# Down-projection weights loaded as neighbouring rows per partition, with the expert hidden units stored in that order

### What is the reference?

```python
def swiglu(h, wg, wu, wd):
    return (jax.nn.silu(h @ wg) * (h @ wu)) @ wd

def moe_swiglu(x, w_router, w_gate, w_up, w_down):
    ...
    def expert_block(args):
        idx, e = args
        xb = t[idx]
        return swiglu(xb, w_gate[e], w_up[e], w_down[e])
    ...
```

### What was edited?

The down weights of an expert's chunk are loaded so that partition p holds the four neighbouring rows 4p to 4p+3 of the chunk, not rows p, 128+p, 256+p and 384+p; a 1 MiB half then has one run of 8 KB per partition where it had two of 4 KB. The dense layer keeps its order. To match, the three writes that put hidden units into SBUF go through `by_unit`: unit 4p+q is written to column 128q+p. Sources are read in their order, and neighbouring elements are written 128 elements apart, four at a time. The count and size of all instructions stay.

```diff
+        def by_unit(v):
+            return v.rearrange("s (q p) -> s p q", q=FT)
...
             def load_down(h, c, w, j, moe=False):
-                v = w.rearrange("(j q p) n -> j p q n", q=FT, p=P)[j]
+                order = "(j p q) n -> j p q n" if moe else "(j q p) n -> j p q n"
+                v = w.rearrange(order, q=FT, p=P)[j]
                 for i in range(2):
                     load(h + i, c + i, v[:, 2 * i:2 * i + 2, :], None, moe)
...
-                    nc.scalar.activation(gate_s, bank[GATE][:, :], ACT.Copy).then_inc(gate_read, 1)
+                    nc.scalar.activation(by_unit(gate_s), bank[GATE][:, :].rearrange("s (p q) -> s p q", q=FT),
+                                         ACT.Copy).then_inc(gate_read, 1)
...
-                    nc.scalar.activation(up_s, bank[UP][:, :], ACT.Copy).then_inc(up_copied, 1)
+                    nc.scalar.activation(by_unit(up_s), bank[UP][:, :].rearrange("s (p q) -> s p q", q=FT),
+                                         ACT.Copy).then_inc(up_copied, 1)
...
-                nc.vector.tensor_tensor(hid_b, bank[UP][:, :], sil_b, ALU.mult).then_inc(prod_done, 1)
+                nc.vector.tensor_tensor(by_unit(hid_b), bank[UP][:, :].rearrange("s (p q) -> s p q", q=FT),
+                                        sil_b.rearrange("s (p q) -> s p q", q=FT), ALU.mult).then_inc(prod_done, 1)
```

### What did one profiled run look like?

How to read it: one execution, slowest core, us unless ns; L and a number is a source line. 1 busy time by engine, 2 the same in 40 slices (tenths; PEclk the granted TensorE clock), 3 DMA queues, 4 the chain that set the end, 5 groups by cost and what they waited for, 6 DMA issues and landing times.

```text
span 1543.1 us, 17797 instructions
## 1 busy us (share of the span) xinstructions
PE 1410.9 (91%) x6797; PEld 1138.7 (74%) x6797; DVE 1180.4 (76%) x1026; ACT 986.4 (64%) x971; POOL 44.7 (3%) x53
## 2 busy tenths in 40 slices
PE   5997999999798869999999999999999999999984
PEld 5956788887795658777877777877777877777773
DVE  5475455555647668888888998898898998898886
ACT  5465443334435446787777777777777787778773
POOL 1040000000002010000000000000000000000000
PEclk9999999999899979999999999999999999999998
DMA  8604445554450625999999999999999999999991
GB/s 277 217 8 151 158 170 193 188 189 164 149 188 5 232 89 202 377 381 377 371 368 368 355 380 380 371 361 384 354 364 381 380 359 373 362 364 383 381 370 47
DMA packets 184040, 430.98 MB, mean 279 GB/s; under 512 B 6780, under 2 KB 9892, under 8 KB 183956
## 3 DMA queue, kind: packets, MB, share of 16 engines
q1 hardware_dynamic: 182996, 426.82, 76.0%
q0 software_dynamic: 960, 3.05, 0.7%
HBM read 428.53 MB, written 1.05 MB: 278 GB/s over the span
## 4 chain that ended last, share of the span: by engine, by line
PE 60%; DVE 24%; issue 8%; ACT 7%; DMA 1%; SPq 0%; DVEq 0%; ACTq 0%
PE bank L1535 17%; PE bank L1537 16%; PE bank L1536 16%; DVE w_lo L954 15%; ACT w_hi L575 5%; PE bank L1848 2%; PE bank L1849 2%; PE bank L1629 1%; PE bank L1894 1%; PE bank L1594 1%; PE bank L1828 1%; DVE arena L1423 1%; DVE at_hi L1416 1%; PE bank L1819 1%; DVE arena L1398 1%
## 5 line engine op out<-in xcount | busy, mean ns | idle before, releaser
L954 DVE TENSOR_TENSOR w_lo<-raw,w_hi 128x2048 fp32r<-128x2048 f32 (+1 forms) x401 | 902.7, 2276 | 204.9 <-ACT w_hi L575 169.7
L575 ACT ACTIVATE w_hi<-raw 128x2048 fp32r<-128x2048 f32 (+1 forms) x366 | 693.1, 1907 | 202.1 <-PE bank L1537 156.0
L1535 PE MATMUL bank<-w_hi,act_hi 128*128 128x512 f32 (+1 forms) x800 | 311.3, 389 | 4.9 <-DVE act_lo L1375 3.4
L1537 PE MATMUL bank<-w_hi,act_lo 128*128 128x512 f32 (+1 forms) x800 | 308.1, 385 | 0.0
L1536 PE MATMUL bank<-w_lo,act_hi 128*128 128x512 f32 (+1 forms) x800 | 308.0, 385 | 0.0
L1848 PE MATMUL bank<-w_hi,act_hi 128*128 128x512 f32 x448 | 182.5, 407 | 22.6 <-DVE w_lo L954 21.5
L1535 PEld LDWEIGHTS bank<-w_hi,act_hi 128*128 128x128 f32 x800 | 151.7, 190 | 35.9 <-DVE act_lo L1375 3.5
L1849 PE MATMUL bank<-w_lo,act_hi 128*128 128x512 f32 x448 | 175.5, 392 | 0.0
L1537 PEld LDWEIGHTS bank<-w_hi,act_lo 128*128 128x128 f32 x800 | 151.5, 189 | 30.5
L1536 PEld LDWEIGHTS bank<-w_lo,act_hi 128*128 128x128 f32 x800 | 151.8, 190 | 29.1
L1535 PE MATMUL bank<-w_hi,at_hi 128*128 128x512 f32 x336 | 134.1, 399 | 9.0 <-DVE w_lo L954 7.6
(11 more groups left out here) (216 smaller groups left out, 1420.7 us busy)
## 6 DMA issues: line engine op xcount, KB each, us to landing
raw<-in_moe_w_gate_dram SPq DMA_DIRECT2D x111, 1024.0 KB, 6.7
raw<-in_moe_w_up_dram SPq DMA_DIRECT2D x110, 1024.0 KB, 7.5
raw<-in_moe_w_down_dram SPq DMA_DIRECT2D x110, 1024.0 KB, 5.9
raw<-in_ffn_w_gate_dram SPq DMA_DIRECT2D x14, 1024.0 KB, 5.1
raw<-in_ffn_w_up_dram SPq DMA_DIRECT2D x14, 1024.0 KB, 5.2
raw<-in_ffn_w_down_dram SPq DMA_DIRECT2D x14, 1024.0 KB, 4.9
raw<-in_b_w_in_dram SPq DMA_DIRECT2D x10, 1024.0 KB, 5.1
raw<-in_a_w_out_dram SPq DMA_DIRECT2D x4, 1024.0 KB, 5.9
```

The costliest lines, as they stand in the source:

```text
L575: nc.scalar.activation(w_hi[:, ring, :, 0:width], src[:, :, 0:width], ACT.Copy).then_inc(cut_hi, 1)
L954: nc.vector.tensor_tensor(w_lo[:, ring, :, 0:width], raw_at(c, turns)[0][:, :, 0:width], w_hi[:, ring, :, 0:width].bitcast(F32), ALU.subtr ...
L1535: nc.tensor.matmul(o, l_hi, r_hi, start=start, stop=False)
L1537: return nc.tensor.matmul(o, l_lo, r_hi, start=False, stop=stop)
```

### What were the times without the change?

| | before |
|---|---|
| median of 3 runs | 1548.86 us |
| profiled execution, its own time | 1545.11 us |
| its span in the profile | 1543.1 us |
| TensorE matmul / VectorE / ScalarE busy | 1410.9 / 1180.4 / 986.4 us |
| 900 to 1100 us: TensorE / VectorE / ScalarE busy | 191.17 / 176.01 / 151.78 us |
| 900 to 1100 us: granted clock, DMA share, GB/s | 1.00, 1.00, 371 |
| 100 to 600 us: DMA share, GB/s | 0.44, 151 |
| experts' gate, up, down halves: median from issue to landing | 6.7, 7.5, 5.9 us |

### What was expected?

The prediction took a loop of engines, VectorE closest to filling it, as the experts' bound. Loads counted 0 us, ScalarE's growth mostly hidden, the product 28 x 0.4 = 11 us: 1560 us, range 1546 to 1571.

### Did it help?

Change in run time: +1.1%.

The changed kernel took 1564.20 us (median of 4 runs, 1558.09 to 1569.99), the kernel before 1548.76 us (median of 4, 1544.15 to 1549.23): ratio 1.0106, 95% interval 1.0063 to 1.0149, so it is slower by about 1%, and the interval stays clear of 1. The profiled execution took 1558.09 us with a span of 1556.1 us, against 1545.11 and 1543.1 before; the 13.0 us between the two spans is what the traces can explain. The interval of the ratio stands for 10 to 23 us, so the 2.4 us between 15.4 us in the median and 13.0 us in the spans are no difference that these runs show.

What follows compares the result with a forecast made beforehand.

Steps and rivals of the forecast that it cites:

- The loads wait for the engines' cuts, so longer runs are worth 0: Experts' stage: the load queue waits for VectorE every time, 697.9 us in all; 8 KB runs counted as 0 us.
- The way to a faster time: Experts' stage: DMA always busy, some ScalarE waits really for late landings, shortened by longer runs; about 1541 us, faster 0.10.
- The bound is a loop of engines, which VectorE comes closest to filling: Experts' stage: VectorE's 301 cuts, 679.1 us of 850, wait for ScalarE, whose cuts wait for TensorE to free a slot.
- A write that hops at every element is slower, by about half the rate: B product (L1423): writing 128 elements apart adds 0.53 us at half rate, 0 without penalty; likeliest near 0.4 us.
- The product's growth passes through 28 times in full: Product, once per pair of chunks between cuts without idle time ahead: growth reaches the end 28 times, 0 to 15 us.
- ScalarE's copies grow by at most 0.44 us and idle time hides most of it: ScalarE's copies (0.595 us, L893): at most 0.44 us more each, mostly hidden by 127.5 us of idle time.
- The sum: Whole kernel: likeliest penalty near 0.4 us per product, 28 x 0.4 = 11 us, giving 1560 us.

### Why was the prediction right, and where it was off?

The change made the kernel 15.4 us slower in the median (1548.76 to 1564.20 us), and the cause is the scattered writes of hidden units into SBUF: VectorE's product and ScalarE's copies of gate and up each take 0.42 to 0.52 us longer. With the three writes scattered and the loads left alone, the kernel took 1562.37 against 1547.88 us, and the stretch of the experts' chunks from the first product to the last grew by 12.46 us, as in the change, whose profiled spans differ by 13.0 us; with the loads changed alone the kernel took 1547.26 against 1547.88 us.

Step by step:

- **The loads wait for the engines' cuts, so longer runs are worth 0.** Right. With the loads alone the ratio was 0.9999 (0.9984 to 1.0014), though 14336 packets had gone and a down half landed after 5.7 in place of 5.9 us. The way to a faster time that the prediction had named, that some of ScalarE's waits are for late landings which longer runs would shorten, fell with it. The Trainium skill, "Perfetto Trace Analysis", under DMA Optimizations, calls batching small transfers into larger ones, as from 2 KB to 4 KB or 8 KB, the primary optimization where HBM use is high and the kernel is DMA-bound. Use was high here (share 1.00, 371 GB/s), but the second condition wasn't met, and the gain was none.
- **The bound is a loop of engines, which VectorE comes closest to filling.** The loop is right: a delay of VectorE alone and one of ScalarE alone both reached the end, as 7.5 and 5.4 us more waiting of TensorE for cuts. That VectorE fills it most isn't what the table says: from 900 to 1100 us it was busy for 176.01 us, TensorE's matmuls for 191.17, though their ends are modelled. And 301 cuts of 2.286 us are 688.1 us; the 679.1 us are busy time, in which overlaps count once. Nothing in the forecast's sum hangs on either.
- **A write that hops at every element is slower, by about half the rate.** Right, for VectorE: the product went from 683 to 1099 ns, 416 ns against the 530 worked out for half the rate and the 400 taken as likeliest. (1099 - 683) / 512 = 0.81 ns per element, on top of the 1.04 that the cut's 2286 ns for 2048 elements and the product's 683 ns for 512 give for writes in order. The hop is the cause, not the rows of four elements: with four neighbours written before each hop it took 685 ns. The Trainium skill, "Vector Engine (DVE) Microarchitecture Reference", in "Measured stream behaviour on trn2", says that a port keeps its full rate while elements come in runs of at least two adjacent words, and gives 1.71 ns per column for a write that hops 4 KiB every element and 2.50 to 2.51 for one that steps 24 words. The two runs agree: 685 ns with runs of four words, and 1.85 ns per element with hops of 128 words, between its two figures.
- **The product's growth passes through 28 times in full.** The place was right, the size was off: with the product scattered alone the stretch of 27 steps between products grew by 8.05 us. 24 of them grew, by 0.29 to 0.37 us each and not by 0.416. In the first three a wait of 0.34 to 0.35 us of VectorE for ScalarE, behind the first cut after the product, took it up. In the others the instruction behind the product starts 0.92 us after the product's start where it had started after 0.60, so 0.09 us of the growth was covered.
- **ScalarE's copies grow by at most 0.44 us and idle time hides most of it.** This step failed. They grew by more, the gate copy from 595 to 1116 ns and the up copy from 587 to 1079 ns, and they weren't hidden: with them scattered alone the stretch grew by 4.59 us. The prediction read slack from ScalarE's 127.5 us of idle time in the whole stage. But the gate copy stands ahead of a run of cuts in which VectorE is full, and there the slack is what VectorE does between `at_lo`, the low part of the turned product, and its next cut. Where a scattered add of 0.66 us stands there, the delay vanished (under 0.07 us); in nine steps with nothing there VectorE was already waiting for ScalarE before the change (its next cut started 0.80 to 1.08 us after `at_lo`, where 0.60 is the least), and 0.44 to 0.51 us each went into the chain.
- **The sum**, 28 x 0.4 = 11 us and 1560 us, came near 12.46 us in the trace by luck, because the two misses offset: the product gave less than counted, the copies gave what had been set to nearly nothing. The measured 1564.20 us lies inside the range of 1546 to 1571.

### What carries over to other kernels?

A layout that lengthens DMA runs has to be matched by whoever writes or reads the other operand, and here that cost more than the runs gave. Before paying, look at what the queue of the loads waits for: here it waited for the engines to free a buffer, every time, and longer runs bought nothing. Where elements must be permuted in SBUF, keep neighbours together at the write (runs of four cost VectorE 685 ns where single elements cost 1099; shorter runs weren't tried), or put the hop where ScalarE reads PSUM (595 ns, as in order).

Slack is a matter of place. An engine's idle time summed over a stage says little of whether a longer instruction is hidden; follow the wait of the engine behind it in each kind of chunk.

### What did the runs show of the hardware that was not expected?

- ScalarE read every fourth float32 of a PSUM bank at no cost: 595 ns for 512 columns, 595 ns in order. Writing SBUF 128 elements apart cost it 1116 ns, (1116 - 595) / 512 = 1.02 ns more per element, more than VectorE's 0.81 ns.
- The DMA engines' share of 1.00 at 371 GB/s (900 to 1100 us) looked like the bound and wasn't: with longer runs alone, 14336 packets fewer, the share stayed at 1.00, the rate was 370 GB/s, and the 27 steps between products took 880.00 us against 879.84; with only VectorE's product made longer the same steps took 887.89 us, though no load had changed.
- ScalarE's copy behind the scattered gate copy (the high part of the turned product), whose own access pattern is unchanged, took 649 ns where it had taken 594, in the change and with ScalarE's writes scattered alone (648 ns); with ScalarE's writes in order and the product scattered it took 593. Part of the price of a scattered write thus shows in the instruction behind it. Why was not tried.
